# A hybrid attention layer: own tokens split inside the joint stretch, mixing ahead of the copies, last two output units in column halves

### What is the reference?

```python
def reference(x, positions, norm_g, w_in, sb_out_g, dsa_out_g, w_out, final_g):
    h = rmsnorm(x, norm_g)                                 # x (1, 1024, 2048) float32
    proj = jnp.einsum('bsd,de->bse', h, w_in)              # all projections in one product
    (sb_q, sb_k, sb_v, sb_gate, dq, dk, dv, dsa_gate, iq, ik, iw) = split(proj)
    o_sb = stick_breaking_attention(sb_q, sb_k, sb_v)      # 8 heads x 128
    o_sb = head_rmsnorm(o_sb, sb_out_g) * jax.nn.silu(sb_gate)
    # indexer (16 heads x 64) scores the causal keys, each query keeps its top 256
    o_dsa = dsa_sparse_attention(rope(dq), rope(dk), dv, rope(iq), rope(ik), iw)
    o_dsa = head_rmsnorm(o_dsa, dsa_out_g) * jax.nn.silu(dsa_gate)   # 8 heads, 2 key/value heads
    mixed = jnp.concatenate([o_sb, o_dsa], axis=-1)
    x = x + jnp.einsum('bse,ed->bsd', mixed, w_out)
    return rmsnorm(x, final_g)
```

### What does the change do?

Three edits. First, the loads and splits of the own tokens (`xo`) move from behind chunk 15 into the joint stretch: half 0 goes between chunks 11 and 12, half 1 between 13 and 14, and VectorE's scaling of a half goes between `y_lo` and the sum of squares of the chunk before it. Second, in the steps of the sparse heads VectorE's `mix(t - 2)` goes ahead of the two copies of the transposes and of the reciprocal, and in step 3 one low split goes behind them. Third, the last two output units are done by column halves: both units' first 512 columns, then both units' second 512, and both units' splits are waited for ahead of the first matmul; VectorE multiplies by the gains of the last half ahead of the reduction.

```diff
+XO_AT = (12, 14)
@@ raw_items
-            + [("x", k) for k in range(X_FIRST, KT)] + [("xo", 0), ("xo", 1), ("w", JOINT), ("w", JOINT + 1), ("xn", 0), ("xn", 1)]
+            + [("x", k) for k in range(X_FIRST, XO_AT[0])] + [("xo", 0)] + [("x", k) for k in range(*XO_AT)] + [("xo", 1)]
+            + [("x", k) for k in range(XO_AT[1], KT)] + [("w", JOINT), ("w", JOINT + 1), ("xn", 0), ("xn", 1)]
@@ vector, project
+            def scale_own(n):
+                src, came_in, count = raw_of(("xo", n))
+                chunks = slice(n * KT // 2, (n + 1) * KT // 2)
+                dve.wait_ge(came_in, count)
+                by_chunk = src[:].rearrange("p (k s) -> p k s", s=P)
+                gains = g[:, chunks].rearrange("p (k a) -> p k a", a=1).broadcast_to([P, KT // 2, P])
+                nc.vector.tensor_tensor(by_chunk, by_chunk, gains, ALU.mult).then_inc(own_scaled, 1)
@@ split_lo: the same lines are taken out of the case kind == "xo"
@@ split_lo, kind == "x", after y_lo
+                    if n + 1 in XO_AT:
+                        scale_own(XO_AT.index(n + 1))
@@ heads and output
+LAST_PIECES = ((0, HALF, "half"), (HALF, HALF, "all"))
+LAST_SQUARES = ((2 * HALF, HALF), (3 * HALF, HALF), (0, HALF), (HALF, HALF))
@@ vector
-        split_out(3)
         for t in range(3, DSA_HEADS + 1):
             if t == ADD_AT:
...
+            mix(t - 2)
             for c in range(2):
                 copy_turned(t - 1, c)
             invert(t - 1)
-            mix(t - 2)
+            if t == 3:
+                split_out(3)
...
         dve.wait_ge(self.half_used, 1)
-        add(0)
+        add(2)
+        gain(2)
         dve.wait_ge(self.wo_used, len(OUT_UNITS))
-        add(1)
-        gain(2)
-        dve.wait_ge(self.last_squared, D_MODEL // HALF)
+        add(3)
+        gain(3)
+        dve.wait_ge(self.last_squared, len(LAST_SQUARES))
...
         nc.vector.tensor_scalar(self.var[:, last], self.ssq[:, last], 1.0 / D_MODEL, EPS, ALU.mult, ALU.add).then_inc(self.var_made, 1)
-        gain(3)
@@ tensor
-                if u == len(OUT_UNITS) - 1 and c == 0:
-                    mm.then_inc(self.half_used, 1)
+        def project_last():
+            units = (len(OUT_UNITS) - 2, len(OUT_UNITS) - 1)
+            for u in units:
+                pe.wait_ge(self.m_lo_made, self.m_turn_of(OUT_UNITS[u][1]) + 1)
+                pe.wait_ge(self.wo_lo_made, u + 1)
+            for at, cols, done in LAST_PIECES:
+                for u in units:
+                    p, r = OUT_UNITS[u][1], u % OUT_SPLIT
+                    piece, last = slice(at, at + cols), u == units[1]
+                    to = self.sc[:].rearrange("p s n -> p (s n)")[:, piece]
+                    nc.tensor.matmul(to, self.m_hi[:, p, :], self.wo_hi[r][:, piece], start=False, stop=False)
+                    nc.tensor.matmul(to, self.m_hi[:, p, :], self.wo_lo[r][:, piece], start=False, stop=False)
+                    mm = nc.tensor.matmul(to, self.m_lo[:, p, :], self.wo_hi[r][:, piece], start=False, stop=last)
+                    if done == "all":
+                        mm.then_inc(self.wo_used, 1)
+                if done == "half":
+                    mm.then_inc(self.half_used, 1)
...
-        for u in range(units_of(DSA_HEADS)[-1] + 1, len(OUT_UNITS)):
+        for u in range(units_of(DSA_HEADS)[-1] + 1, len(OUT_UNITS) - 2):
             if u == LAST_M_AT:
                 turn_m(DSA_HEADS - 1)
             project_out(u)
+        project_last()
```

More of the change, by code:

```diff
@@ L853, in split_lo @@
                     chunks = slice(n * KT // 2, (n + 1) * KT // 2)
[L854 to L857, removed]
                 if (kind, n) == ("x", 0):
@@ L1925, in scalar @@
             split_out(u)
-        for n, c in enumerate(OUT_ORDER):
+        for n, (at, cols) in enumerate(LAST_SQUARES):
             act.wait_ge(self.added, n + 1)
@@ L1929, in scalar @@
                 act.wait_ge(self.last_squared, n)
-            nc.scalar.activation(self.x_sq[:], self.x2[:, c * HALF:(c + 1) * HALF], ACT.Square,
-                                 accum_out=self.parts[:, c:c + 1]).then_inc(self.last_squared, 1)
+            nc.scalar.activation(self.x_sq[:, 0:cols], self.x2[:, at:at + cols], ACT.Square,
+                                 accum_out=self.parts[:, n:n + 1]).then_inc(self.last_squared, 1)
         c = OUT_ORDER[3]
@@ L2072, in vector, with add @@
         dve.wait_ge(self.last_in, 16)
-        def add(c):
-            cols = slice(c * HALF, (c + 1) * HALF)
-            nc.vector.tensor_tensor(x2[:, cols], (acc if c >= 2 else sc)[:, c % 2, :], x2[:, cols], ALU.add).then_inc(self.added, 1)
+        def add(n):
+            at, cols = LAST_SQUARES[n]
+            s, first = divmod(at % UNIT, HALF)
+            nc.vector.tensor_tensor(x2[:, at:at + cols], (acc if at >= UNIT else sc)[:, s, first:first + cols],
+                                    x2[:, at:at + cols], ALU.add).then_inc(self.added, 1)
         def gain(n):
@@ L2083, in vector @@
         dve.wait_ge(self.wo_used, PART_DONE)
-        add(2)
-        add(3)
+        add(0)
+        add(1)
         gain(0)
@@ L2203, in project_out @@
                 mm = nc.tensor.matmul(to, self.m_lo[:, p, :], self.wo_hi[r][:, cols], start=False, stop=last)
-                if u == len(OUT_UNITS) - 1 and c == 0:
+            mm.then_inc(self.wo_used, 1)
[13 more added lines that the diff above has]
+                    if done == "all":
+                        mm.then_inc(self.wo_used, 1)
+                if done == "half":
                     mm.then_inc(self.half_used, 1)
-            mm.then_inc(self.wo_used, 1)
         score(0)
```

### Where does the old version spend its time?

The page is one execution under the profiler, slowest core; times in us unless marked ns, Lnnn a source line. Parts: engine busy times, 40 slices in busy tenths (PEclk is TensorE's granted clock), DMA queues, the critical chain, the costliest instruction groups (busy, mean ns, idle before and its releaser), DMA issues.

```text
span 661.9 us, 9066 instructions; the slowest of 8 cores (655.1 to 661.9 us)
## 1 busy us (share of the span) xinstructions
PE 626.0 (95%) x3392; PEld 532.7 (80%) x3392; DVE 499.5 (75%) x694; ACT 351.1 (53%) x511; POOL 93.9 (14%) x85
## 2 busy tenths in 40 slices
PE   4997999999999999999999999999999999899994
PEld 2776677877788899899888889989999999777883
DVE  4996876677666766647666579869989899888886
ACT  6975756676666643524344434643533334764563
POOL 2001000000000010031100000142252842100000
PEclk9997999999999999969999999999999999999998
DMA  7978979989999984452712114439453310794582
GB/s 242 272 203 237 284 254 288 298 253 288 293 289 304 295 272 162 160 183 95 207 33 72 55 39 125 155 109 333 188 189 138 127 64 7 242 321 145 181 280 66
DMA packets 41164, 128.22 MB, mean 194 GB/s; under 512 B 4480, under 2 KB 10768, under 8 KB 40608
## 3 DMA queue, kind: packets, MB, share of 16 engines
q1 hardware_dynamic: 36944, 114.44, 54.5%
q0 software_dynamic: 3744, 12.66, 5.8%
q10 hardware_dynamic: 432, 0.53, 0.3%
HBM read 115.82 MB, written 11.80 MB: 193 GB/s over the span
## 4 chain that ended last, share of the span: by engine, by line
PE 75%; DVE 9%; issue 6%; DMA 5%; ACT 3%; SPq 0%; POOLq 0%; DVEq 0%; POOL 0%; ACTq 0%
PE acc L1122 7%; PE acc L1123 7%; PE acc L1121 7%; PE acc L1652 5%; PE acc L1655 5%; PE acc L1654 5%; PE quad L1149 4%; PE quad L1151 4%; PE quad L1150 4%; PE quad L1666 3%; DVE w_lo L848 2%; PE quad L1266 2%; PE quad L1265 2%; PE quad L1264 2%; PE a_o_ps L2168 2%
## 5 line engine op out<-in xcount | busy, mean ns | idle before, releaser
L848 DVE TENSOR_TENSOR w_lo<-raw,w_hi 128x512 fp32r<-128x512 f32 x176 | 118.5, 691 | 59.1 <-ACT w_hi L668 58.3
L668 ACT ACTIVATE w_hi<-raw 128x512 fp32r<-128x512 f32 x178 | 109.0, 629 | 96.5 <-PE acc L1123 55.2
L1121 PE MATMUL acc<-y_hi,w_hi 128*128 128x512 f32 (+3 forms) x256 | 93.0, 363 | 1.6 <-DVE w_lo L848 1.6
L1123 PE MATMUL acc<-y_hi,w_lo 128*128 128x512 f32 (+3 forms) x256 | 92.5, 361 | 0.0
L1122 PE MATMUL acc<-y_lo,w_hi 128*128 128x512 f32 (+3 forms) x256 | 92.5, 361 | 0.0
L1149 PE MATMUL quad<-w_hi,own_hi 128*128 128x512 f32 x160 | 65.4, 409 | 2.6 <-DVE w_lo L848 2.6
L1151 PE MATMUL quad<-w_hi,own_lo 128*128 128x512 f32 x160 | 63.3, 396 | 0.0
L1150 PE MATMUL quad<-w_lo,own_hi 128*128 128x512 f32 x160 | 63.2, 395 | 0.0
L1121 PEld LDWEIGHTS acc<-y_hi,w_hi 128*128 128x128 f32 x256 | 48.5, 190 | 10.3 <-issue 1.5
L1122 PEld LDWEIGHTS acc<-y_lo,w_hi 128*128 128x128 f32 x256 | 48.5, 190 | 7.8
L1123 PEld LDWEIGHTS acc<-y_hi,w_lo 128*128 128x128 f32 x256 | 48.5, 190 | 7.3
(11 more groups left out here) (321 smaller groups left out, 1518.4 us busy)
## 6 DMA issues: line engine op xcount, KB each, us to landing
raw<-in_w_own SPq DMA_DIRECT2D x54, 512.0 KB, 6.8
a_wo_raw<-in_w_out SPq DMA_DIRECT2D x32, 512.0 KB, 5.2
raw<-in_w_fold SPq DMA_DIRECT2D x16, 512.0 KB, 5.2
left<-in_w_own SPq DMA_DIRECT2D x13, 512.0 KB, 6.8
share<-in_w_own SPq DMA_DIRECT2D x13, 512.0 KB, 6.3
folded<-fold_out POOLq DMA_DIRECT2D x8, 768.0 KB, 4.9
raw<-folded SPq DMA_DIRECT2D x12, 512.0 KB, 3.8
raw<-in_x_t SPq DMA_DIRECT2D x11, 512.0 KB, 6.7
```

The costliest lines, as they stand in the source:

```text
L668: nc.scalar.activation(w_hi[r][:, 0:width], src[:, cols], ACT.Copy).then_inc(hi_made, 1)
L848: nc.vector.tensor_tensor(w_lo[r][:, 0:width], src[:, cols], w_hi[r][:, 0:width].bitcast(F32), ALU.subtract).then_inc(lo_made, 1)
L1121: nc.tensor.matmul(out, w_hi[r][:, cols], y_hi[:, k, toks], start=k == 0, stop=False)
L1123: mm = nc.tensor.matmul(out, w_lo[r][:, cols], y_hi[:, k, toks], start=False, stop=k == KT - 1)
```

### How fast was the old version?

| | |
|---|---|
| time, median of 3 runs | 673.4 us (664.48 to 674.48) |
| profiled execution, its own time | 663.68 us |
| its span on the slowest core (core 7) | 661.9 us |
| spans of the 8 cores | 655.1 to 661.9 us |
| mean granted TensorE clock of the cores | 0.983 to 0.993 |
| TensorE matmul busy | 626.0 us (95%) |
| VectorE busy | 499.5 us (75%) |
| ScalarE busy | 351.1 us (53%) |
| GpSimd busy | 93.9 us (14%) |
| HBM | 193 GB/s over the span |

### Faster or slower?

The kernel needs nearly the same time, 0.49% less.

The kernel after the change took 661.49 us (median of 7 runs), the kernel before 664.48 us (median of 7, taken with it). The ratio is 0.9951, with a 95% interval of 0.9937 to 0.9966: 3.3 us less (2.3 to 4.2), worked out on 664.48 us. The profiled execution took 661.49 us; its slowest core was core 1. Executions in which the cores of one die ran at a lower mean granted clock (one of the seven after the change, at 731.06 us) are left out of the ratios.

A forecast was written before the change was run, and what follows sets the result against it. TensorE, busy 626.0 of 661.9 us, was taken as the bound; savings of 2, 1.7 and 0.4 us, less 0 to 0.5, summed to 3.5 to 4 from 664.5, about 661. Predicted 662 us, range 657 to 671.

The forecast's parts named there:

- The idle of TensorE ahead of the indexer weights moves rather than vanishes; what is won is the clock: Own tokens: TensorE's 4.29 us wait moves among the chunks; 48 indexer-weight matmuls take 2.6 instead of 5.1 us; net 2 us saved.
- The indexer weights would begin 0.6 us later: After the joint stretch: last y_lo ends near 55 instead of 49.90 us, so indexer weights begin near 59, about 0.6 later.
- Two gaps of about 2.5 us may pull the clock to half inside the joint stretch: Strongest way to slower: two chunks there take 4.7 us each instead of 2.35, indexer weights start late; about 668 us.
- Mixing ahead: Sparse heads' steps: the value matmuls' waits for m, 2.1 us in all, go, less the step waiting for copies: 1.7 us.
- The earlier wait for the last low split costs 0 to 0.5 us: Last output units: the last low split ends at 649.71 us, unit 30 begins at 649.89; the cost is 0 to 0.5.
- The root takes 0.55 instead of 0.93 us once no gain of VectorE runs beside it: Closing norm: the last gain (0.68 us) no longer runs beside GpSimd's root, 0.55 instead of 0.93 us; 0.4 us saved.
- The sum, 3.5 to 4 us: Whole kernel: own tokens, mixing ahead and last units together save 3.5 to 4 us from 664.5, giving about 661.

### Why was the prediction right in its range, and where its steps missed?

The forecast was 662 us with a range of 657 to 671, and 661.49 was measured. The main cause of the gain is that TensorE, which bounds the kernel, lost two kinds of time less. In each of the sparse heads' steps the values no longer wait for `m`: from their first transposes to the last matmul the stretch fell from 82.0 to 79.5 us on every core whose clock held, and with this reordering alone it was 79.5 or 79.6 us on all eight. And the 48 indexer-weight matmuls run at full instead of half clock: in the profiled execution the own groups begin at 60.9 instead of 62.8 us.

- **The idle of TensorE ahead of the indexer weights moves rather than vanishes; what is won is the clock.** Right. The indexer weights begin at the same time (58.05 us before and after) and take 2.9 instead of 4.75 us, means of the cores. The price was a little high: 2.5 us were expected from the slowest core's 5.1 us; it is 1.9 in the mean. Filling the wait of the old kernel with 16 useless matmuls, no split moved, brought the own groups from 62.8 to 60.8 us and the time to 0.9949 of before (0.9923 to 0.9975). The Trainium skill's page "TensorE: Matmul & The Clock Gate" (What's actually happening) says that a gate passes clock pulses by how busy the engine has lately been; this run agrees: over the same matmuls the granted clock was 1.00 on every core instead of 0.56 in the mean, with nothing changed but the work ahead of them.
- **The indexer weights would begin 0.6 us later.** Missed: no later in the profiled execution of the full change. It was the wrong kind of number: the start now hangs on when the second half of the own tokens lands, and on whether the clock falls behind the wait that follows. With only the own tokens moved the time was 0.9952 of before (0.9927 to 0.9977), but the execution that was profiled had starts from 57.7 to 61.1 us over the cores, mean 60.2, and its own groups began no earlier than before (63.1 us). Of the 3.4 us between two of its cores, 1.9 were a half that landed later; the wait behind it was then 3.42 instead of 2.60 us, the clock fell to 0.50, and that was the other 1.5.
- **Two gaps of about 2.5 us may pull the clock to half inside the joint stretch**, named as the way to slower. Its premise came true: the gaps came, and on six of the eight cores the clock fell to half inside the joint stretch. On the slowest core a gap of 3.30 us came and the clock was at 0.62 for the next four us; its own groups began at 62.6 us, only 1 us before those of the slowest core of the old kernel. It did not outweigh the rest, since the half clock lasts 3.4 us on these six cores and about 7 us on seven cores of the old kernel; on two of the eight cores there is none.
- **Mixing ahead: 1.7 us.** The mechanism was right, the term mis-sized: 2.4 us. It was read from the row of waits, 2.1 us in all, less the copies. That row counts idle time from the modelled end of the matmul ahead; in four of the six steps it says 0.15 us where the values' start moved by 0.32 and the step became 0.4 shorter. Against that, the one long wait of 1.49 us gave less than expected: 0.76 us of it stayed, as a wait for the copies.
- **The earlier wait for the last low split costs 0 to 0.5 us.** It cost nothing: on the slowest core the split ends 1.2 us ahead of the last two output units, and with only the last units and the closing norm changed the stretch stayed at 82.0 us.
- **The root takes 0.55 instead of 0.93 us once no gain of VectorE runs beside it.** Right, 0.38 us, and 0.14 more ahead of it. The Trainium skill's page "SBUF — State Buffer" (Who interferes with whom) says that a VectorE instruction with two SBUF inputs contends with a GpSimd instruction that reads SBUF. The trace agrees: the gain, a product of two SBUF operands, ran from 654.69 to 655.37 us, beside the root of 0.93 us that began at 654.85, and no longer runs beside it.
- **The sum, 3.5 to 4 us.** Measured 3.3 (2.3 to 4.2). Near, and partly by luck: two misses offset each other. The stages of the profiled executions add to 4.8 us a core (1.9 + 2.4 + 0.14 + 0.38), more than forecast, while the slowest core went from 661.9 to 659.7 us: it gained 1.0 us up to the own groups, and its head stretch took 81.1 us because the clock stood at 0.57 from 571 to 575 us; it also had 0.53 from 281 to 292. The fall near 281 us is in the kernel before too, on four of its eight cores, so the change does not cause it. The one near 571 us came once more, with the wait filled and the heads in the old order, so the new order of the head steps is not needed for it; no core had it in the traces of the four kernels that keep the 4.3 us wait. That the slowest core counts does not explain the rest: the mean span over all compared executions is 654.9 us, which is 2.9 to 3.6 less than the 657.8 and 658.5 of the kernel before, measured beside the experiments, and so no larger a gain than that of the time. The profiled execution was 2 us better than that mean. How much of the 1.5 us between 4.8 and 3.3 is owed to late landings and lost clock in the joint stretch in the other executions, and how much to falls near 281 us, stays open.

### What carries over to other kernels?

Price a wait of TensorE by two numbers: its length, and the work behind it that runs at half clock; removing the second alone, by filling the wait, was worth 2 us here. Cutting the wait into shorter ones gave as much in one profiled execution and nothing in another, since the clock can fall behind a shorter wait too (3.30 and 3.42 us here). On an engine with pipelined instructions, size a removed wait by start-to-start spacing against the engine's back-to-back pace, not by the idle time of the row of waits. Do not take the sum of stages of one profiled execution for the gain: here it was 4.8 us, and 3.3 over the compared executions.

### What did the runs show of the hardware that was not expected?

- The clock falls near 281 us on some cores of an execution and not on others that run the same instructions: 45 matmul records against 77 in the same 11 us. In the kernel before, the cores with it had spans of 658.8 to 661.9 us, those without it 655.1 to 657.4.
- Between the cores of one execution the start of a stage differed by 3.4 us (57.7 to 61.1), once VectorE, which sets the pace, had to wait for a 512 KB load in the middle of the stretch: 1.9 us by the landing, 1.5 by the clock that fell behind the longer wait.
- Two waits of 2.64 and 2.17 us left the clock at 1.00 on core 6 after the change, while one of 2.27 us on core 0 was followed by 3.4 us at half clock, in the same instructions: the length of the wait alone did not decide it here.
